# Ranked experts, a narrower form for half of them, six weight slots and remainders on GpSimd in a two-layer hybrid encoder

**Profile.** How to read it: one execution, slowest core, us unless ns; L and a number is a source line. 1 busy time by engine, 2 the same in 40 slices (tenths; PEclk the granted TensorE clock), 3 DMA queues, 4 the chain that set the end, 5 groups by cost and what they waited for, 6 DMA issues and landing times. The chain is left out here.

```text
span 2540.5 us, 32760 instructions
## 1 busy us (share of the span) xinstructions
PE 2408.3 (95%) x11718; PEld 1969.6 (78%) x11718; DVE 1845.3 (73%) x2212; ACT 1458.0 (57%) x1784; POOL 484.1 (19%) x429
## 2 busy tenths in 40 slices
PE   8989999899999999999997999997998999999997
PEld 7768877577877888888886877875887888888884
DVE  7748855668479888899883141478678889988983
ACT  6338843323127788788874241267426788877872
POOL 0001100101002333243320000036001433322321
PEclk9999999989989999999998999999998999999999
DMA  5110002210348999999994032022428999999997
GB/s 183 34 68 1 2 16 71 75 34 13 125 150 316 379 375 396 366 393 386 381 377 132 11 117 82 34 51 94 151 99 314 361 368 382 380 369 373 400 382 265
DMA packets 95674, 540.20 MB, mean 213 GB/s; under 512 B 19405, under 2 KB 31278, under 8 KB 70487
## 3 DMA queue, kind: packets, MB, share of 16 engines
q1 hardware_dynamic: 73830, 499.76, 50.7%
q0 software_dynamic: 19008, 33.61, 5.4%
q10 hardware_dynamic: 2736, 5.51, 0.6%
HBM read 519.37 MB, written 55.08 MB: 226 GB/s over the span
## 5 line engine op out<-in xcount | busy, mean ns | idle before, releaser
L2456 DVE TENSOR_TENSOR wL_rest<-ring,wH 128x2048 fp32r<-128x2048 f32 x384 | 869.5, 2288 | 122.4 <-ACT wH L2387 116.9
L2387 ACT CAST wH<-ring 128x2048 fp32r<-128x2048 f32 x384 | 731.1, 1911 | 183.8 <-DMA ring<-in_moe_w 167.2
L2251 PE MATMUL psum<-wH,xgH 128*128 128x512 f32 x1024 | 406.5, 397 | 13.2 <-DVE xgL L2456 13.1
L2253 PE MATMUL psum<-wH,xgL 128*128 128x512 f32 x1024 | 399.3, 390 | 0.0
L2259 PE MATMUL psum<-wL_rest,xgH 128*128 128x512 f32 x1024 | 274.5, 390 | 0.0
L2251 PEld LDWEIGHTS psum<-wH,xgH 128*128 128x128 f32 x1024 | 192.4, 188 | 56.9 <-issue 10.2
L2259 PEld LDWEIGHTS psum<-wL_rest,xgH 128*128 128x128 f32 x1024 | 192.2, 188 | 40.3
L2253 PEld LDWEIGHTS psum<-wH,xgL 128*128 128x128 f32 x1024 | 192.7, 188 | 37.8
L2251 PE MATMUL psum<-wH,hidH 128*128 128x512 f32 x512 | 207.3, 405 | 3.9 <-DVE hidL L2456 3.9
L2253 PE MATMUL psum<-wH,hidL 128*128 128x512 f32 x512 | 201.4, 393 | 0.0
L2168 POOL COPY gidx<-slots 128x1 int32 (+1 forms) x60 | 65.1, 1085 | 470.5 <-PE psum L2268 470.5
(11 more groups left out here) (466 smaller groups left out, 4755.3 us busy)
## 6 DMA issues: line engine op xcount, KB each, us to landing
ring<-in_moe_w SPq DMA_DIRECT2D x188, 2048.0 KB, 9.7
ring<-in_ev_w_in SPq DMA_DIRECT2D x6, 2048.0 KB, 8.4
ring<-in_od_w_in SPq DMA_DIRECT2D x6, 2048.0 KB, 8.8
ring<-in_moe_w SPq DMA_DIRECT2D x16, 512.0 KB, 7.9
xnT<-in_moe_w SPq DMA_DIRECT2D x4, 2048.0 KB, 13.2
xn_scratch<-xn_route SPq DMA_DIRECT2D x14, 512.0 KB, 2.6
v_att<-in_x SPq DMA_DIRECT2D x8, 512.0 KB, 4.7
ring<-in_ev_w_out SPq DMA_DIRECT2D x2, 2048.0 KB, 7.8
```

What stands on the lines that cost most here:

```text
L2251: nc.tensor.matmul(psum[:, bank, :], xh[:, k, :], w3[0][:, n, cols], start=(half == 0 and n == 0), stop=False)
L2253: nc.tensor.matmul(psum[:, bank, :], xl[:, k, :], w3[0][:, n, cols], start=False, stop=False)
L2387: nc.scalar.copy(half_of(wH, b, e, c, half), raw(e, c, half)).then_inc(w_high, 1)
L2456: return nc.vector.tensor_tensor(out, whole, high.bitcast(F32), ALU.subtract)
```

**Starting point.**

| | before |
|---|---|
| median of 3 runs | 2533.58 us (2531.31 to 2536.4) |
| span of the profiled execution | 2540.5 us |
| TensorE busy | 2408.3 us, 95% |
| VectorE busy | 1845.3 us, 73% |
| ScalarE busy | 1458.0 us, 57% |
| GpSimd busy | 484.1 us, 19% |
| DMA | 540.20 MB, mean 213 GB/s |
| mean granted TensorE clock | 0.975 |

**Computes.**

```
def hier_moe(x, wg, bg, we, be, w1, w3, w2):
    ...
    g_idx = jnp.argmax(g_logits, axis=-1)                       # 1 of 4 groups
    top_p, top_e = lax.top_k(jax.nn.softmax(e_logits), TOP_K)   # 2 of 8 experts in it
    ...
    eid = (g_idx[:, None] * EXPERTS_PER_GROUP + top_e).reshape(-1)
    ...
    def expert_block(args):
        xe, e = args
        hid = jax.nn.silu(xe @ w1[e]) * (xe @ w3[e])            # 1024 -> 512, twice
        return hid @ w2[e]                                      # 512 -> 1024
    ...
    out = jax.ops.segment_sum(yb * buf_gate[:, None], buf_tok, num_segments=t)
```

**Change tried.**

- At the end of the routing phase the 32 experts are ranked on chip by their token counts (experts 0 and 1 keep the first two places). `lists.order` holds the expert of each rank, `rank` the rank of each expert.
- `experts` runs in 16 pairs. The first place of a pair takes the next of the ranks 0 to 16 (the first pair takes ranks 0 and 1 in both places); the second place of the pairs 1 to 15 takes the ranks 17 to 31. These 15 "small" experts have 64 token places instead of 128. What is beyond them goes into the further blocks, whose number may be 16 at most.
- A small expert does gate and up with its rounded activations in columns 0 to 63 of the stationary operand and their remainder in columns 64 to 127 (`stacked_product`): one matmul with `wH` makes both terms, in the upper and the lower half of the PSUM bank's partitions. A half takes 8 matmuls instead of 12. The two parts are added afterwards: ScalarE copies the lower half down (`lower_gate`, `lower_up`), VectorE adds (`sum_gate`, and an add in `multiply`). The out product is as before, with 64 rows.
- The second half of the up chunk (c = 1, half 1), of every expert but the first, has its remainder made by GpSimd instead of VectorE (`by_gpsimd`).
- Weights go into six slots: the three of `ring` and three that were only used by the further blocks (`w_over`: two halves of `xnT`, and `ow2`). The further blocks' weights are loaded once the last chunks in these slots have been split.
- GpSimd and SyncE read the expert's number from `order`; the lists for the further blocks are made in `y` and a tile of their own.

```diff
+LESS = P // 2
+PAIRS = NE // 2
+WIDE = PAIRS + 1
...
@@ out_route, TensorE @@
+                        total(0, NT - 1)
                         places(7, 0)
+                        total(NT - 1, NT).then_inc(totalled, 1)
...
-                        for j in range(NT):
-                            nc.tensor.matmul(psum[:, LB, TOTAL:TOTAL + NE], onesR[:], both[:, j, :], start=(j == 0), stop=(j == NT - 1))
+                        pe.wait_ge(compared, 1)
+                        nc.tensor.matmul(psum[0:NE, YT, 0:NE], ahead, ones[0:NE, 0:NE], start=True, stop=True)
+                        nc.tensor.matmul(psum[:, XT + 1, 0:NE], ones[0:NE, :], ahead, start=True, stop=True
+                                         ).then_inc(ranked, 1)
+                        pe.wait_ge(matched, 1)
+                        nc.tensor.matmul(psum[:, LB, 0:NE], number, is_rank, start=True, stop=True
+                                         ).then_inc(ordered, 1)
...
@@ out_route, VectorE @@
+                        dve.wait_ge(totalled, 1)
+                        did(V.scalar_tensor_tensor(out=row_key, in0=psum[0:NE, XT, 0:NE], ...))
+                        step(V.scalar_tensor_tensor(out=col_key, in0=psum[0:NE, 3, 0:NE], ...))
+                        V.tensor_tensor(ahead, col_key, row_key, ALU.is_gt).then_inc(compared, 1)
...
+                        dve.wait_ge(ranked, 1)
+                        V.tensor_tensor(is_rank, psum[0:NE, YT, 0:NE], at_rank, ALU.is_equal).then_inc(matched, 1)
+                        did(V.tensor_copy(lists.rank[:], psum[:, XT + 1, 0:NE]))
+                        step(V.tensor_scalar(lists.less[:], psum[:, XT + 1, 0:NE], WIDE - 0.5, float(P - LESS), ...))
+                        did(V.scalar_tensor_tensor(out=lists.load[:], in0=psum[:, XT, 0:NE], ...))
...
+                        dve.wait_ge(ordered, 1)
+                        did(V.tensor_copy(lists.order[:], psum[:, LB, 0:NE]))
                         step(weigh(0, gH[:].bitcast(F32)))
...
@@ experts @@
+                def small(i, b):
+                    return b == 1 and not (isinstance(i, int) and i == 0)
+                def slot(i, b, c):
+                    if first(i, b):
+                        return c
+                    return (2, 3, 4)[c] if b else (5, 0, 1)[c]
+                def place(slot_n):
+                    return ring[:, (s0 + slot_n) % RING, :] if slot_n < RING else w_over[slot_n - RING]
+                def by_gpsimd(i, b, c, half):
+                    return c == 1 and half == 1 and not first(i, b)
+                def rank_of(i, b):
+                    return WIDE + i - 1 if b else i + 1
...
@@ GpSimd @@
+                        def split(i, b):
+                            c, half = 1, 1
+                            pool_e.wait_ge(w_high, 2 * chunk(i, b, c) + half + 1)
+                            nc.gpsimd.tensor_tensor(half_of(wL, i, b, c, half), raw(i, b, c, half),
+                                                    half_of(wH, i, b, c, half).bitcast(F32), ALU.subtract
+                                                    ).then_inc(pool_rest, 1)
...
+                        with pool_e.Fori(4, PAIRS) as i:
+                            for b in range(2):
+                                fetch(i, b)
+                                split(i - 1, b)
+                                give(i - 2, b)
...
@@ TensorE @@
+                        def stacked_product(bank, i, b, c, half, ks):
...
+                            def both_parts(n, stop):
+                                return nc.tensor.matmul(psum[:, bank, :], xgH[:, ks[n], :], w3[0][:, n, :],
+                                                        start=(half == 0 and n == 0), stop=stop)
+                            last = len(ks) - 1 if half else len(ks)
+                            for n in range(last):
+                                both_parts(n, False)
+                            wait_rest(pe, i, b, c, half)
+                            for n, k in enumerate(ks):
+                                ins = nc.tensor.matmul(psum[S, bank, :], xgH[:, k, S], w3[1][:, n, :],
+                                                       start=False, stop=False)
+                            if half:
+                                ins = both_parts(last, True)
+                            ins.then_inc(w_used, 1)
...
@@ ScalarE @@
+                        def lower_gate(i, b):
+                            if small(i, b):
+                                act.wait_ge(w_used, after(i, b, 0))
+                                act.wait_ge(hid_ok, 2 * i + b)
+                                nc.scalar.copy(act_h[S, :], psum[LESS:P, 2, :]).then_inc(low_gate, 1)
...
@@ VectorE @@
+                        def split(i, b, c, half):
+                            if by_gpsimd(i, b, c, half):
+                                return
+                            dve.wait_ge(w_high, 2 * chunk(i, b, c) + half + 1)
...
+                            if small(i, b):
+                                dve.wait_ge(low_up, i)
+                                nc.vector.tensor_tensor(hid[S, :], hid[S, :], psum[S, 3, :], ALU.add
+                                                        ).then_inc(us_ok, 1)
+                                dve.wait_ge(us_ok, i)
+                                nc.vector.tensor_tensor(hid[S, :], act_h[S, :], hid[S, :], ALU.mult).then_inc(hid_ok, 1)
```

More of the change, by code:

```diff
@@ new lines, in one_pair, with before, chunk, after @@
+                def one_pair(i):
+                    return isinstance(i, int) and i == 1
+                def before(i, b):
+                    return (i, 0) if b else (i - 1, 1)
+                def chunk(i, b, c):
+                    return c if first(i, b) else 6 * i + 3 * b - 1 + c
+                def after(i, b, c):
+                    return 2 * chunk(i, b, c) + 2
+                def half_of(w, i, b, c, half):
+                    at = c if first(i, b) else b + c + 1
+                    return w[:, at % 2, 2048 * half:2048 * (half + 1)]
@@ new lines, in gate @@
+                        def gate(i, b, c):
+                            if c == 0 and not first(i, b):
+                                pe.wait_ge(silu_ok, 2 * i + b)
+                            if c == 1 and not first(i, b):
+                                pe.wait_ge(hid_ok, 2 * i + b)
+                            for half in range(2):
+                                ks = range(4 * half, 4 * half + 4)
+                                if small(i, b):
+                                    stacked_product(2 + c, i, b, c, half, ks)
+                                else:
+                                    product((2 + c,), xgH, xgL, i, b, c, half, ks, slice(0, P))
@@ new lines, in out, with one @@
+                        def out(i, b, at_i, at_b, c):
+                            pe.wait_ge(hl_ok, 2 * i + b + 1)
+                            if not first(i, b):
+                                pe.wait_ge(y_moved, 2 * i + b)
+                            for half in range(2):
+                                product((5, 6), hidH, hidL, at_i, at_b, c, half, range(2 * half, 2 * half + 2),
+                                        S if small(i, b) else slice(0, P))
+                        def one(i, b):
+                            pe.wait_ge(xl_ok, 2 * i + b + 1)
+                            gate(i, b, 0)
+                            if not first(i, b):
+                                turn_hid(*before(i, b))
+                            gate(i, b, 1)
+                            if not (isinstance(i, int) and 2 * i + b == LAST):
+                                turn_x(*((i + 1, 0) if b else (i, 1)))
+                            if not first(i, b):
+                                out(*before(i, b), i, b, 2)
@@ new lines, in over_part @@
+                            if e == 1:
+                                dve.wait_ge(gates_ok, 1)
+                                step(V.tensor_tensor(hit, chosen, same(lists.less[:], 16, NE), ALU.mult))
+                                step(V.tensor_reduce(F2[:], hit, AX, ALU.add))
+                                step(V.tensor_tensor(F2[:], F2[:], Ff, ALU.add))
+                                did(V.tensor_tensor(hit, chosen, same(starts, 16, NE), ALU.mult))
+                                did(V.tensor_tensor(cmp, each(to_over, OVERP, NE), same(ends, OVERP, NE), ALU.is_ge))
+                                step(V.tensor_scalar(q[:], F2[:], 1.0 / P, MAGIC, ALU.mult, ALU.add))
@@ L2610, in moe @@
                 halves = xnT[:].rearrange("p k t -> p (k t)").rearrange("p (c n) -> p c n", c=2)
-                w = (halves[:, 0, :], halves[:, 1, :], w2[:])
-                experts(layer, lists, total, y, yidx, oidx, w)
+                w = (halves[:, layer, :], halves[:, 1 - layer, :], w2[:])
+                experts(layer, lists, total, yidx, oidx, w)
         @phase
```

579 lines of the change are left out of this document (342 added, 237 removed).

**Forecast.** The prediction took TensorE to bound the expert stage before, VectorE after: span 2540.5 plus 30 x (37.2 - 35.69) = 45.3 plus 9.4 for ranking and lists gives 2595, with the median 6.9 lower 2588 us; 8-in-10 range 2505 to 2650.

**Effect.** Slower: a run takes 1.1% more time than it did.

The changed kernel takes **2565.21 us** (median of 4 runs, 2557.62 to 2567.65) against 2534.99 us before (4 runs on the same chip, 2531.31 to 2536.75). The ratio is 1.0111, with a 95% interval of 1.0093 to 1.0129: slower by some 30 us.

What follows compares the result with a forecast made beforehand.

Steps and rivals of the forecast that it cites:

- The loop: Expert stage: 30 pairs of experts go from 35.69 to 37.2 us each, losing 45.3 us.
- Ranking and lists: Ahead of and early in each layer's expert stage: ranking 2.2 us, half of the lists' 5.1; together 9.4 us.
- The exclusion: Expert stage: when both read SBUF, VectorE two tensors, whichever of VectorE and GpSimd begins keeps the other standing until done.
- The price for one half: GpSimd's 128x2048 weight remainder: 4.7 us, extrapolated from additions of 128x256 and 128x512; bounds 4.2 and 6.2.
- The step that failed: Expert stage: GpSimd's half never overlaps VectorE's PSUM work, so VectorE stands 2 x 4.7 us a pair.
- What the pair hangs on: Expert stage: VectorE's 27.15 us of work plus standing and number copies, 37.2 us, exceeds TensorE, DMA and ScalarE.
- TensorE: 31.8 forecast: Expert stage: the small expert's fewer matmuls save 3.6 us, taking TensorE's pair from 35.4 to 31.8 us.
- DMA: 33.9 forecast: Expert stage: loads for a pair take 33.9 us, chosen between 31.8 (hidden under TensorE) and 35.2.
- the fourth rival: Expert stage: exclusion costs less but DMA is the floor at 35.2 to 35.6 us a pair; 2528 to 2540; chance 0.06.
- The first: Expert stage: GpSimd's half falls where VectorE waits or works out of PSUM; pair 34.6, time 2510 us; chance 0.22.
- The second: Expert stage: exclusion hardly matters and DMA bounds; pair 33.9, time 2489 us; chance 0.12.
- The third: Expert stage: TensorE idles 5 us in 37 and its clock falls at times to 1.2 GHz; about 2650 us; chance 0.05.

Runs made afterwards that it cites:

- the extra half: Against the changed kernel: VectorE makes all remainders, and GpSimd makes its own again into an unread buffer from the fourth pair on; 2671.4 us, ratio 1.0531.
- that run: Against the run with VectorE alone: in wide experts ScalarE and VectorE move the tokens before the first weight half; 2567.6 us, ratio 1.0121.
- VectorE alone: Against the changed kernel: VectorE makes all remainders and GpSimd none; 2526.7 us, ratio 0.9957, pair 34.5 us.
- the lists laid elsewhere and GpSimd's halves kept: Against the changed kernel: list operations moved to where VectorE waits or one expert later, scratch moved from `y` to the marks' buffer; 2555.8 us, ratio 1.0079.

**Why the prediction was right, and where not.**

**The result.** 2588 forecast, 2565 measured: slower, inside the range, and partly by luck. The loop was to lose 45.3 us; in the profiled execution its 28 later intervals a layer lose 3.0 in all. Ranking and lists were to lose 9.4 us; the first three intervals alone lose 18.1.

**The exclusion: right.** That a subtraction on GpSimd and one on VectorE don't run beside each other, read from the scan and from one copy, is what the extra half shows: 8.4 us of standing a pair for 9.2 of GpSimd. This is also the rule of the Trainium skill (SBUF — State Buffer, Who interferes with whom), and the trace agrees. The price for one half, 4.7 us from the step between two widths, measured 4.59 in the small experts. (The Trainium skill's GPSIMD Engine Reference, section 3.1, has 4497 ns for an addition of 2048 elements.) Undoing GpSimd's part alone turns the change from slower to faster.

**Its weight in the sum: too large.** The step that failed is "GpSimd's subtraction runs beside none of the operations that take one input from PSUM". The gate's sum lay inside it, undisturbed, and so did VectorE's waits for ScalarE. VectorE stood 5.1 us a pair, not 9.4. The pair was 35.85, not 37.2.

**What the pair hangs on: wrong.** The prediction let the sum of VectorE's work and standing over the whole pair set its length. Ten halves or twelve made no difference (34.4, 34.5), and 3.6 us of standing in the wide expert cost nothing. What sets the pair is a chain over several engines: TensorE's 21.9 us from the wide expert's gate to the end of the small one's, then ScalarE's copies, then a run of VectorE's without a gap up to `xgL`. Only standing inside that run counts, 1.54 us, of which 1.3 reach the pair. I had counted loads of engines, and not which of VectorE's operations somebody waits for.

**TensorE: 31.8 forecast, 32.8 seen** in the fastest undisturbed pairs, of which it stood 0.5. **DMA: 33.9 forecast**, and the weight queue moved a pair's bytes in 34.0 to 34.4 us in layer 1, where the fourth rival had 35.2 from the busy times. A chunk took 5.1 us of busy time there (88.8% of 200 us for 34.8 chunks) where it had been 5.2, and the busy share was 1.01 in place of 0.99. So the size was near, though DMA set the pace of neither the changed kernel nor the loop at 34.5, where ScalarE waited for no weights; pairs of 35.4 to 37 us with late weights are not explained by it.

**Lists and ranking: too small.** 9.4 us forecast. The kernel with only these parts and the six slots lost 12 to 16. The working took half of the lists' 5.1 us as hidden by loads; in the interval that ends with the third SiLU (27.4 us where it was 19.1) VectorE had nothing to hide them. Missed outright were the buffer shared with `y` and the clock: TensorE stood 7.56 us and its clock was at the lower level for 6.8. Ranking itself cost about what was said: the last operation on VectorE in routing ended 4.3 us after the slots where it was 2.8, so 1.5 a layer against 2.2.

**The rivals.** The first (GpSimd's half beside waits and PSUM work, 34.6) describes rightly what happened on VectorE in part, and its pair is that of the run without GpSimd; in the changed kernel the standing in the small expert kept it away. The second, in which the exclusion hardly matters, is ruled out by the extra half. The third, the clock, came at the start and not in the loop.

**What to carry to other kernels.**

Before work goes to an engine that keeps another standing, follow the chain that sets the loop and ask where the standing falls: here 3.6 us ahead of the engine's own waits were free, and 1.54 us inside a run without a gap cost 1.3. A wait that shows on the busiest engine need not cost anything either, if it would wait for something else right behind it. An engine's relief is worth only what it lies above the next bound, and the cheapest way to learn that is a run in which the moved work is cut to one column. When bookkeeping is added ahead of a full pipeline, put it where its engine waits, and give it scratch that nobody in the pipeline needs.

**What the runs showed of the hardware that was not expected.**

- The exclusion starves the small side. With VectorE's weight halves back to back, a GpSimd copy of 64 numbers took 13.10 us and the issue of an indirect transfer 14.90 (0.18 and some 1.0 at best). A busier VectorE thus made token traffic late, with no more bytes moved: 372 GB/s from 1100 to 1300 us in that run, against 387 from 1000 to 1200 with VectorE alone.
- An operation of VectorE with one input from PSUM ran inside GpSimd's subtraction in its usual 0.68 us. Only those with two inputs from SBUF stood.
- The granted clock fell to its lower level in TensorE's waits of 7.56 and 7.61 us (for 6.8 and 10.2 us) and of 5.41 us with VectorE alone (6.8), and 0.4 us behind one of 4.07 us with the lists laid elsewhere and GpSimd's halves kept (3.4). It did not fall with a wait of 2.36 us.
- A DMA busy share of 0.99 was not the most that the engines gave: from 2100 to 2300 us the run with VectorE alone moved 73.06 MB of weights at a share of 1.01, where the kernel before moved 70.65 in 200 us of its loop.
